# Value pieces 2 and 3 between the sparse queries, and memory of keys and values loaded into sooner

## What was changed

The value pieces 2 and 3 move behind the pointwise map and to the end of the group in the stream. On TensorE piece 2 follows the score of tile 1, and piece 3 is done in two halves after the score of tile 3; tiles 4 and 5 are scored before and just after the first output piece. Window memory 2 and 3 is taken two to four pieces later in the stream, the memory of keys, values and mixing sooner. The orders of ScalarE and VectorE follow (the VectorE part is not shown).

```diff
@@ -92,7 +92,7 @@
 STREAM += [("keys", 0), ("iq", 3), ("pool", 0), ("nq", 0), ("cmp", 0)]
 STREAM += [(_name, _i) for _i in (1, 2) for _name in ("keys", "pool", "nq", "cmp")]
 STREAM += [("nq", 3), ("cmp", 3), ("pool", 3), ("keys", 3)]
-STREAM += [("v", 0), ("v", 1), ("dq", 0), ("v", 2), ("dq", 1), ("v", 3), ("dq", 2), ("dq", 3), ("pw", 0)]
+STREAM += [("v", 0), ("v", 1), ("dq", 0), ("dq", 1), ("pw", 0), ("v", 2), ("dq", 2), ("dq", 3), ("v", 3)]
 STREAM += [("out", k) for k in range(KT)]
 for _g in range(FF_GROUPS + 1):
     if _g < FF_GROUPS:
@@ -116,7 +116,7 @@
 
 def by_pool(n):
 
-    return STREAM[n] in (("v", 1), ("dq", 0), ("v", 2), ("dq", 1), ("v", 3), ("gate", 1))
+    return STREAM[n] in (("v", 1), ("dq", 0), ("dq", 1), ("v", 2), ("dq", 2), ("dq", 3), ("gate", 1))
 
 
 BY_POOL = [n for n in SPLIT if by_pool(n)]
@@ -137,15 +137,13 @@
 EARLY_END = AT["out", 12]
 SPARE_END = AT["gate", 0]
 AHEAD = RAW_SLOTS + 1 + SPLIT_SLOTS + 1
-GROWTH = [(AT["dq", 3], RAW_LATE, ("window", 0)), (AT["pw", 0], RAW_LATE + 4, ("window", 0)),
+GROWTH = [(AT["v", 3], RAW_LATE, ("window", 0)), (AT["out", 0], RAW_LATE + 4, ("window", 0)),
           (AT["out", 2], RAW_LATE + 1, ("window", 1)), (AT["out", 3], RAW_LATE + 5, ("window", 1)),
-          (AT["out", 6], RAW_LATE + 2, ("window", 2)), (AT["out", 7], RAW_SPARE, ("window", 2)),
-          (AT["out", 10], RAW_LATE + 3, ("window", 3)), (AT["out", 11], RAW_SPARE + 1, ("window", 3)),
-          (AT["out", 7] + AHEAD + 6, RAW_LAST, ("keys", None)),
-          (AT["out", 8] + AHEAD + 7, RAW_LAST + 1, ("values", None)),
-          (AT["out", 8] + AHEAD + 8, RAW_LAST + 2, ("values", None)),
-          (AT["out", 9] + AHEAD + 9, RAW_LAST + 3, ("mixing", None)),
-          (AT["out", 9] + AHEAD + 10, RAW_LAST + 4, ("mixing", None))]
+          (AT["out", 8], RAW_LATE + 2, ("window", 2)), (AT["out", 9], RAW_SPARE, ("window", 2)),
+          (AT["out", 13], RAW_LATE + 3, ("window", 3)), (AT["out", 14], RAW_SPARE + 1, ("window", 3)),
+          (AT["gate", 0], RAW_LAST, ("keys", None)),
+          (AT["up", 1], RAW_LAST + 1, ("values", None)), (AT["up", 2], RAW_LAST + 2, ("values", None)),
+          (AT["gate", 4], RAW_LAST + 3, ("mixing", None)), (AT["gate", 5], RAW_LAST + 4, ("mixing", None))]
 
 
 SLOT, BEFORE, USE = [], [], []
@@ -534,7 +532,7 @@
                     low_part(pool, nc.gpsimd, at, lo_pool)
                     done[0] += 1
 
-            low_through(AT["v", 3])
+            low_through(AT["dq", 3])
 
             low_ready(pool, LAST_EARLY)
             nc.gpsimd.dma_start(norm_rows[:, :], norms).then_inc(norms_loaded, 16)
@@ -914,50 +912,49 @@
             fold_queries(1, QUERY_BANK)
             pe.wait_ge(mix_lo, 4)
             own_quarter("dq", 0, DQ_BANK)
-            value_piece(2)
             compressed_scores()
             scores(0)
             own_quarter("dq", 1, DQ_BANK)
-            value_piece(3)
             pointwise()
             scores(1)
-            turn_compressed()
+            value_piece(2)
             own_quarter("dq", 2, DQ_BANK)
             scores(2)
+            turn_compressed()
             own_quarter("dq", 3, DQ_BANK)
             turn(0)
             scores(3)
+            value_piece(3, range(2))
+            pe.wait_ge(q_out, 2)
+            pe.wait_ge(scored, 4)
+            fold_queries(0, QUERY_BANK)
+            value_piece(3, range(2, 4))
+            turn(1)
+            scores(4)
 
 
             pe.wait_ge(v_out_scalar, 2)
-            pe.wait_ge(q_out, 2)
             pe.wait_ge(cmp_t_ready, 1)
             out_piece(0)
-            pe.wait_ge(scored, 4)
-            fold_queries(0, QUERY_BANK)
+            scores(5)
             pe.wait_ge(v_out_vector, 2)
             weigh(0)
-            turn(1)
-            out_piece(1)
             weigh(1)
             weigh_compressed(0)
-            scores(4)
             turn(2)
+            out_piece(1)
+            turn(3)
+            weigh(2)
             out_piece(2)
-            weigh(2)
-            turn(3)
-            out_piece(3)
             weigh(3)
             weigh_compressed(1)
-            scores(5)
-            out_piece(4)
             turn(4)
-            out_piece(5)
+            out_piece(3)
             weigh(4)
             turn(5)
-            out_piece(6)
+            out_piece(4)
             weigh(5)
-            for e in range(7, KT):
+            for e in range(5, KT):
                 out_piece(e)
 
             def fold_rows():
...
-            high_through(AT["v", 2])
             act.wait_ge(normed, 1)
...
-            high_through(AT["dq", 1])
+            high_through(AT["v", 2])
             queries(1, 1, QUERY_BANK)
-            high_through(AT["v", 3])
             high_through(AT["dq", 2])
             exponentials(0)
...
+            exponentials(1)
+            normalised(1)
             high_through(AT["out", 0])
...
+            used(act, "v", 3)
+            for i in range(2):
+                nc.scalar.copy(v_nat[:, i, :], psum[:, V_BANKS[i], 0:W_V]).then_inc(v_out_scalar, 1)
+            turned_out(1)
+            high_through(AT["out", 2])
+            exponentials(4)
...
```

More of the change, by code:

```diff
@@ L1175, in _ @@
                     .then_inc(cmp_prob, 1)
+            act.wait_ge(pw_done, 1)
+            for b in range(4):
+                nc.scalar.activation(mix[:, 4 + b, 0:OWN], psum[:, CONV_BANK, (2 + b) * OWN:(3 + b) * OWN], ACT.Identity,
+                                     bias=vecs[:, b, V_PB:V_PB + 1]).then_inc(mix_hi, 1)
+            exponentials(1)
+            normalised(1)
             high_through(AT["out", 0])
[L1177 to L1180, removed]
+            exponentials(2)
             act.wait_ge(cmp_t, 1)
@@ L1183, in _ @@
                 .then_inc(cmp_t_ready, 1)
[L1184 to L1189, removed]
+            normalised(2)
+            turned_out(0)
             used(act, "dq", 3)
             nc.scalar.copy(q_rows[:, 0, :], psum[:, DQ_BANK, :]).then_inc(q_out, 1)
-            turned_out(0)
-            high_through(AT["out", 2])
-            normalised(2)
             exponentials(3)
+            high_through(AT["out", 1])
             normalised(3)
             queries(0, 2, QUERY_BANK)
-            high_through(AT["out", 3])
-            turned_out(1)
+            used(act, "v", 3)
[4 more added lines that the diff above has]
+            exponentials(4)
+            high_through(AT["out", 3])
+            normalised(4)
+            exponentials(5)
+            head_high(MIX_NSA, PV_BANK[0], 3)
+            normalised(5)
+            turned_out(2)
             high_through(AT["out", 4])
-            turned_out(2)
-            exponentials(4)
-            normalised(4)
+            turned_out(3)
             high_through(AT["out", 5])
-            head_high(MIX_NSA, PV_BANK[0], 3)
-            turned_out(3)
+            head_high(MIX_NSA + 2, PV_BANK[2], 6)
+            turned_out(4)
             high_through(AT["out", 6])
[L1208 to L1211, removed]
+            head_high(MIX_DSA, PV_BANK[4], 7)
+            turned_out(5)
             high_through(AT["out", 7])
[L1213 to L1216, removed]
             head_high(MIX_DSA + 2, PV_BANK[5], 8)
@@ L1430, in _ @@
             pick_rounds(6, TOPK // 8)
-            link(nc.vector.tensor_scalar(score[:, :], score[:, :], 0.5 * PICKED, MASKED, ALU.is_gt, ALU.mult))
-            link(nc.vector.tensor_tensor(score[:, :], score[:, :], dist, ALU.add))
             add_distance(0)
@@ L1443, in _ @@
             ins.then_inc(cmp_shift, 1)
-            low_through(AT["dq", 2])
             ve.wait_ge(gates_ready, 2)
@@ L1453, in _ @@
             ins.then_inc(cmp_inverse, 1)
[L1454 to L1457, removed]
             add_distance(1)
-            low_through(AT["out", 0])
-            inverse(1)
-            low_through(AT["out", 1])
             for b in range(4):
@@ L1464, in _ @@
                            op0=ALU.add)
+            inverse(1)
+            link(nc.vector.tensor_scalar(score[:, :], score[:, :], 0.5 * PICKED, MASKED, ALU.is_gt, ALU.mult))
+            link(nc.vector.tensor_tensor(score[:, :], score[:, :], dist, ALU.add))
+            low_through(AT["v", 3])
             add_distance(2)
+            low_through(AT["out", 0])
             inverse(2)
             add_distance(3)
+            inverse(3)
+            low_through(AT["out", 1])
+            used(ve, "v", 3)
+            for i in range(2, 4):
+                nc.vector.tensor_copy(v_nat[:, i, :], psum[:, V_BANKS[i], 0:W_V]).then_inc(v_out_vector, 1)
+            add_distance(4)
             low_through(AT["out", 2])
-            inverse(3)
+            inverse(4)
+            add_distance(5)
             low_through(AT["out", 3])
-            add_distance(4)
+            inverse(5)
+            head_low(MIX_NSA, PV_BANK[0], 10)
             low_through(AT["out", 4])
-            inverse(4)
+            head_low(MIX_NSA + 2, PV_BANK[2], 12)
             low_through(AT["out", 5])
```

(2 more changed lines are left out.)

## What the kernel has to compute

```python
parts = jnp.split(x @ w_in[l], IN_OFFSETS, axis=-1)
y_pool = _pool_mixer(u_pool, ...)
y_conv = _conv_module(c_a, c_g, ...)
y_dsa = _dsa_attention(d_q, d_k, d_v, i_q, i_k, i_w, slopes_dsa)
y_nsa = _nsa_attention(n_q, n_ck, n_cv, n_sk, n_sv, n_wk, n_wv, n_g, ...)
mix = jnp.concatenate([y_pool, y_conv, y_dsa, y_nsa], axis=-1)
x = _layernorm(DN_ALPHA * x + mix @ w_out[l], ln1_g[l], ln1_b[l])
gate, up = jnp.split(x @ w_gate_up[l], 2, axis=-1)
x = _layernorm(DN_ALPHA * x + (jax.nn.silu(gate) * up) @ w_down[l], ln2_g[l], ln2_b[l])
```

## Where the time went without the edit

| | us |
|---|---|
| median of 3 runs | 657.75 (655.49 to 659.82) |
| the profiled execution | 662.85 |
| span of its slowest core | 661.0 |
| PE, DVE, ACT busy | 579.8, 500.5, 408.8 |
| mean rate of the transfers over the span | 305 GB/s |

### One profiled run, no edit

One profiled execution on the slowest core, in us unless ns is written; L12 is line 12 of the kernel. 1 busy time (PEld: TensorE's weight loads), 2 busy tenths in 40 slices (PEclk: granted clock), 3 DMA queues, 4 the chain that ended last, 5 costly groups with the idle time before them and its releaser, 6 DMA issues.

```text
span 661.0 us, 6720 instructions; the slowest of 8 cores (652.8 to 661.0 us)
## 1 busy us (share of the span) xinstructions
PE 579.8 (88%) x2686; PEld 438.7 (66%) x2686; DVE 500.5 (76%) x407; ACT 408.8 (62%) x339; POOL 34.1 (5%) x27
## 2 busy tenths in 40 slices
PE   7899999999997898969999999787786968778694
PEld 6577776689985664747676777565565746556473
DVE  2666689879356697779797989777777877777785
ACT  2655554363556685768687887666666566666671
POOL 0000000024400013000000000000000000000000
PEclk9999999999998999899999999999999999999998
DMA  8999999693999679999999999999999999999960
GB/s 208 312 308 290 321 316 301 207 305 133 309 344 353 230 224 335 348 338 340 341 331 333 345 340 332 336 331 337 340 340 337 336 334 337 337 335 340 337 249 33
DMA packets 29663, 201.61 MB, mean 305 GB/s; under 512 B 3320, under 2 KB 3320, under 8 KB 7104
## 3 DMA queue, kind: packets, MB, share of 16 engines
q1 hardware_dynamic: 29232, 199.41, 91.0%
q0 software_dynamic: 400, 1.78, 0.9%
HBM read 200.65 MB, written 0.52 MB: 304 GB/s over the span
## 4 chain that ended last, share of the span: by engine, by line
PE 37%; DMA 35%; DVE 16%; ACT 8%; issue 2%; DVEq 0%; ACTq 0%; SPq 0%
DMA raw_last<-in_weights 15%; DVE w_lo L468 14%; DMA raw_late<-in_weights 11%; DMA raw<-in_weights 9%; ACT w_hi L1051 7%; PE psum L645 3%; PE psum L602 3%; PE psum L647 3%; PE psum L646 3%; PE psum L603 3%; PE psum L565 2%; PE psum L567 2%; PE psum L566 2%; PE psum L665 2%; PE psum L667 2%
## 5 line engine op out<-in xcount | busy, mean ns | idle before, releaser
L602 PE MATMUL psum<-w_hi,own 128*128 128x512 f32 x400 | 167.1, 418 | 47.3 <-DVE w_lo L468 45.7
L1051 ACT CAST w_hi<-raw 128x2048 fp32r<-128x2048 f32 (+3 forms) x68 | 124.8, 1840 | 96.7 <-DMA raw<-in_weights 40.8
L468 DVE TENSOR_TENSOR w_lo<-raw,w_hi 128x2048 fp32r<-128x2048 f32 (+3 forms) x63 | 139.2, 2213 | 45.1 <-ACT w_hi L1051 45.1
L468 DVE TENSOR_TENSOR w_lo<-raw_late,w_hi 128x2048 fp32r<-128x2048 f32 x61 | 139.2, 2289 | 35.4 <-ACT w_hi L1051 35.3
L603 PE MATMUL psum<-w_lo,own 128*128 128x512 f32 x400 | 157.8, 395 | 0.0
L1051 ACT CAST w_hi<-raw_late 128x2048 fp32r<-128x2048 f32 x61 | 116.2, 1909 | 48.0 <-DMA raw_late<-in_weights 30.7
L602 PEld LDWEIGHTS psum<-w_hi,own 128*128 128x128 f32 x400 | 75.8, 189 | 90.8 <-DVE w_lo L468 59.9
L468 DVE TENSOR_TENSOR w_lo<-raw_last,w_hi 128x2048 fp32r<-128x2048 f32 x41 | 93.3, 2289 | 18.6 <-ACT w_hi L1051 18.5
L1051 ACT CAST w_hi<-raw_last 128x2048 fp32r<-128x2048 f32 x41 | 77.7, 1906 | 27.7 <-DMA raw_last<-in_weights 22.2
L603 PEld LDWEIGHTS psum<-w_lo,own 128*128 128x128 f32 x400 | 75.9, 190 | 14.1 <-issue 0.5
L645 PE MATMUL psum<-w_hi,hidden 128*128 128x512 f32 x176 | 71.4, 406 | 8.2 <-DVE w_lo L468 8.0
(11 more groups left out here) (214 smaller groups left out, 696.9 us busy)
## 6 DMA issues: line engine op xcount, KB each, us to landing
raw<-in_weights SPq DMA_DIRECT2D x66, 1024.0 KB, 15.8
raw_late<-in_weights SPq DMA_DIRECT2D x62, 1024.0 KB, 29.6
raw_last<-in_weights SPq DMA_DIRECT2D x43, 1024.0 KB, 32.7
raw_early<-in_weights SPq DMA_DIRECT2D x5, 768.0 KB, 9.5
raw<-in_x SPq DMA_DIRECT2D x6, 512.0 KB, 9.4
raw_early<-in_weights SPq DMA_DIRECT2D x3, 1024.0 KB, 12.2
raw<-in_weights SPq DMA_DIRECT2D x3, 768.0 KB, 8.5
raw_spare<-in_weights SPq DMA_DIRECT2D x2, 1024.0 KB, 17.4
```

What stands on the lines that cost most here:

```text
L468: engine.tensor_tensor(lo, raw_of(n), hi.bitcast(F32), ALU.subtract).then_inc(done, 1)
L602: nc.tensor.matmul(psum[:, bank, :], own[:, k, :], hi[:, cols], start=k == 0, stop=False)
L1051: nc.scalar.copy(parts_of(at)[0], raw_of(at)).then_inc(hi_done, 1)
```

## On the chip

Change in run time: -1.5%.

The kernel after takes 648.47 us (median, 646.32 to 649.4) against 658.17 us before: a ratio of 0.9852, with a 95% interval of 0.981 to 0.9894. The 658.17 us are the median of four executions, the first three of which stand in the table before. Medians here are of all executions of a kernel; the ratios, and the gains worked out from them, leave out the few in which the cores of one die were slow at a lower clock. The profiled execution took 649.4 us, and the span of its slowest core is 647.6 us. Busy time hardly moved (PE 578.6, DVE 499.0, ACT 408.6 us); the mean rate of the transfers rose from 305 to 311 GB/s.

The account below looks back on a forecast made before the run. Transfers at 341 GB/s from 250 us were taken as the bound; 8 to 9.8 us of the later gap plus 2 to 3 of the earlier, less 2 for waits, gave about 9.5 us less: 648.0 us, between 643.0 and 655.0.

Parts of the forecast that it names:

- What bounds the kernel: From 250 us on, weights come at full rate, 341 GB/s; time lost in the attention stage is the transfers' rest.
- The later gap: Transfers' rest at 220 to 240 us, 9.8 us in the kernel before; 8 to 9.8 us expected to go.
- the memory of the values: Value slots in SyncE's stream of pieces: claimed to be taken three to four pieces earlier.
- The last weighing: On TensorE, at 231.51 us before: expected after five output pieces instead of seven, some 13 us sooner.
- The earlier gap: Transfers' rest at 150 to 160 us, 9.6 us: 2 to 3 us expected to go, one more piece issued first.
- The short waits: New waits for value piece 2's memory, and piece 3 ahead of the first output piece: 2 us set against the gain.
- The danger: SyncE stops at the keys' slot, the gap moves forward and grows, about 663 us; chance of slower 0.06.

## Looking back

### Why the prediction was right, and where a step missed

**The main cause.** The gain is that the DMA engines rest less between 200 and 250 us: the mean rate of the eight cores there rose from 262.8 to 325.6 GB/s, which is 62.9 x 50 / 341 = 9.2 us of transfers; the kernel became 9.7 us faster. It is shown by a run that kept the new order of all engines and only made SyncE, which issues the transfers, wait for the last weighing, in place of the last score, before it loads into the memory of the keys. The transfers rested again (149 and 218 GB/s at 210 to 230 us, in place of 350 and 327), and the kernel took 655.5 us, 2.5 us less than before. TensorE's order and its busy time from 210 to 240 us were those of the kernel after, and the first piece held back was split at 240.56 us in place of 240.65; so attention that is done sooner is not the gain in itself. The Trainium skill sets as the general goal to keep the matmul engine at high utilization (Perfetto Trace Analysis, Optimizing DMA Performance, Optimization Strategies); in this stretch equal TensorE time went with 7 us of difference at the end, and the transfers decided.

**What bounds the kernel.** The prediction said that from 250 us on the weights come at the full rate, so that only rests of the transfers count. In the kernel after the DMA share is 1.00 at 339 GB/s from 260 to 600 us, and what is lost before that is not won back. With both cores of each memory domain at work, the Trainium skill gives a share of about 358 GB/s for each core (HBM Reference, Specifications (TRN2)). The 339 GB/s measured here lie 5% below that share; an estimate from that figure of the Trainium skill is 18 us over those 340 us, and no run here shows whether any of it can be had.

**The later gap.** The forecast was that 8 to 9.8 of the 9.8 us in which the transfers rest from 220 to 240 us would go; on the slowest core this rest fell by 8.2 us, to 1.6. Both parts of the change are in this. The new order alone, with the memory taken where it was, made the kernel 650.3 us: it brings 7.7 us, since output pieces are used up sooner and free their slots (that of output piece 8 was loaded into again at 228.05 us in place of 234.62, 1.7 us of which was there before the stretch). Which of the moves in that order brings it, no run separates. The sooner places in the stream alone, with the old order, gave 659.6 us against 657.9: nothing, since SyncE issues in order and stood 17.7 us at the slot of the keys until the last score. On top of the new order they are worth some 2 us; that share is the less certain one, as the intervals of the runs with and without them overlap (ratios of 0.981 to 0.9894 and 0.9865 to 0.9899). The prediction had the memory of the values taken three to four pieces sooner; by the stream it is three.

**The last weighing.** The forecast was some 13 us sooner. On the slowest cores it went from 231.51 to 219.78 us, 11.7 us, of which 1.2 us was there before the stretch began.

**The earlier gap: the step that missed.** The prediction counted 2 to 3 us for one more megabyte issued ahead of SyncE's wait for the memory of the first input window, and set 2 us of new short waits against it. The megabyte did come (148 GB/s at 150 to 160 us, against 46 with only that wait put back, which is 1.0 MB or 3.0 us), but no gain from it shows. With only that wait put back where it was, the kernel took 647.65 us, no more than the kernel after, and the issue behind the pointwise map stood at 174.14 us in place of 174.10. The pointwise map's own piece holds the slot that output piece 4 needs, so the transfers run into this wait (8.4 us of SyncE's time) either way. In the kernel before, the same one-piece shift alone gave 657.3 us against 657.9, with the won time lost again at 210 to 230 us. So the term was about 0 in place of 2 to 3 us. The waits set against it cost about 0 too, as the next paragraph shows, and the two errors cancelled: that the sum came out at 648.0 against 648.5 us is in part luck.

**The short waits.** The prediction named two new waits: for the memory of value piece 2, and for piece 3, which stands ahead of the first output piece. SyncE's waits for value pieces come to 10.3 us in four, but the DMA share is 1.00 from 180 to 190 us, where the wait for piece 2 ends, and 1.00 to 1.02 in the two windows after it, where that for piece 3 ends; these two cost nothing that the transfers show. The wait that did show, and that the prediction did not name, was for the slot of the pointwise piece: SyncE's wait for that piece grew from 2.5 us in the kernel before to 8.4, and the DMA share at 170 to 180 us is 0.78.

**The danger.** The strongest case against the forecast was that SyncE stops at the slot of the keys. With the new order it waits 0.6 us there; with the old order and the sooner places it stopped for 17.7 us, and the kernel took 659.6 us. That the scores come first is what the sooner places need.

### What to carry to other kernels

Where a long stretch runs at the rate of the transfers, count the bytes that have come by its start; a gap ahead of it costs what the transfers rest in it, and an idle engine only what it keeps from them. Ask for each gap which wait ends it and which stands next: in two kernels here a gap closed ahead of another wait for slots gave its time back there. With one issuer in order, a slot may stand early in the stream only if its release also comes early, so move the work that frees memory first and the place in the stream after it.

### What had not been expected of the hardware

One wait at the head of an in-order queue of issues held back transfers whose own slots were free: with SyncE made to wait for the last weighing and let go at 220.79 us, the next issue followed at 221.16 us, 0.37 us later; in the kernel after, the piece for that slot was issued at 208.06 us. And a rest of the transfers that ended some 20 us ahead of the first use of the piece held back (its split at 240.56 us) still counted at the end, over 400 us later. In the run with that wait the rest at 210 to 230 us is 10 x (1 - 149/341) + 10 x (1 - 218/341) = 9.2 us, of which the kernel after had 0.4, and of the 8.8 us between them 7.1 showed in the time. The stretch from 250 to 600 us runs at a DMA share of 0.99 to 1.00 in every kernel here, at 334 to 341 GB/s on the slowest core, so next to nothing is won back in it.
